# The gate factor of a gated conv-MLP computed tokens-first from split operands and turned, in a one-layer decoder trunk on eight cores

## Chip, cores, metric

One Trainium2 chip, all 8 NeuronCores, one launch. Cores 0 to 3 are on die 0, cores 4 to 7 on die 1. Each core computes 128 of the 1024 tokens, and no core sends anything to another. The metric is the device time of the slowest core in microseconds.

## What is computed

The layer has a recurrent mixer and a sliding-window attention side by side, then a gated conv-MLP, then a gated per-layer embedding. The change lies in the MLP (`D_FF` = 2816, model width 1024, everything float32):

```python
def conv_ffn(u, w_up, conv_w, conv_b, w_down):
    h = u @ w_up
    a, b = h[..., :D_FF], h[..., D_FF:]
    a = causal_depthwise_conv3(a, conv_w) + conv_b
    return (jax.nn.silu(a) * b) @ w_down

h = h + jnp.concatenate([y_hg, y_at], axis=-1) @ w_out[i]
h = h + conv_ffn(rmsnorm(h, g_ffn[i]), w_up[i], conv_w[i], conv_b[i], w_down[i])
gate = jax.nn.sigmoid(rmsnorm(h, g_ple[i]) @ w_ple_gate[i])
h = h + gate * (p[i] @ w_ple_up[i])
return rmsnorm(h, g_final)
```

`b` is the gate factor. Below, a `U` tile is 128 of the 2816 columns that make `a`, a `W` tile 128 of those that make `b`, and a `D` tile 128 rows of `w_down`; there are 22 of each.

## The kernel before

Every engine's stream is written out by hand, with semaphores between them. A core holds its 128 tokens and 2 tokens ahead of them (`OH` = 130) with the features on the partitions: 8 tiles of 128 features.

**Two ways to multiply.** `whole` (L858) and `up_a` (L1110) take float32 operands as they are: the weight tile is stationary and 128 or 130 token columns move; in the profile each such matmul shows as two records. The split way writes an operand as high plus low part in fp32r (`split_high` on ACT, L520: a rounded copy; `split_low` on DVE, L1221: the rest) and adds up three products, high by high, low by high and high by low, with 512 columns moving. V, K, Z, E, D and the final gate weights T go this way.

**Weights** come in units of 512 KB. SP (L430) issues their loads in the order of `UNITS` into a ring of 11 slots, and 3 more from `EXTRA_FROM` on; a slot is used again 14 units later, once `freed` says so: a D when DVE has made its low part, a U or W when PE has used it. D0 to D3 have a place of their own. T has its own buffers.

**The MLP.** After the output projection (L1070), DVE adds the residual (`h1`, L1532) and ACT makes `u2 = g * h1`, not normalised (L666), and squares. The sum of squares gives a column of inverse norms, spread over all partitions by matmuls (L1161, L1162) and copied to `R2`. Then for tile i:
- PE: `up_a(i)` into one of 3 banks, `up_b(i)` (`whole`) into one of 3 others, later `down(i)`, which adds g (128 tokens stationary) by D (512 columns moving) into banks 0 and 1, six matmuls (L1142 to L1144), over all 22 tiles.
- DVE: g(i-1) = factor from PSUM by silu (L1557); `a` scaled by `R2` (L1560); the first tap with the bias (L1562); the low part of g(i-1) (L1566); taps 2 and 3 (L1570, L1573); the low part of D(i+1); every second iteration from 3 on the low part of a T tile (L1580); silu (L1584).
- ACT: the high part of g(i-1) (L685), the sigmoid (L689), the high part of D(i+2) (L520, which waits until it has landed), every second iteration from 2 on the high part of a T tile (L678).

The factor of the norm that `b` lacks is applied per token when the MLP's result is added to `h1` (L1591), so g is made with normalised a and raw b. PE's order in loop i is:

```python
for i in range(LAST_DOWN):              # 18
    if i + UP_LEAD < FT:                # 4
        up_a(i + UP_LEAD)
    if i + GATE_LEAD < FT:              # 3
        up_b(i + GATE_LEAD)
    down(i, 0)
    down(i, 1)
up_b(FT - 1)
```

and then the last four D tiles, first for one half of the columns, then for the other. "Loop i" below is PE's, "iteration i" that of ACT or DVE. PE's loop i waits in `down(i)` for what DVE makes in iteration i+1, and in `up_a(i+4)` for its scaled `a`.

## Time and profile before

| | |
|---|---|
| time, median of 3 runs | 327.52 us (326.93 to 331.71) |
| the profiled execution | 327.44 us |
| its span, slowest core | 325.7 us (core 1) |
| spans of the cores | 324.8 to 325.7 (die 0), 307.1 to 307.7 (die 1) |
| mean granted clock | 0.920 (die 0), 0.994 (die 1) |
| busy, share of core 1's span | PE 97%, weight loads 88%, DVE 56%, ACT 37%, POOL 20% |
| read from HBM per core | 61.15 MB, 189 GB/s over the span |

All eight cores run one program, on different tokens. The granted clock is that of TensorE as a share of 2.4 GHz. A matmul's length in the timeline has a pipelined part in it: what one costs in a stream is the distance from start to start. In a row of the timeline, "[0.79 <-DMA ...]" is the idle time ahead of it and what ended it.

### The profile page before, as it was taken

The page shows a single profiled execution, that of the slowest core. Times are in us where ns is not written, and L with a number is a line of the kernel's source. Part 1 is how long each engine was busy: PE and PEld are TensorE (multiplying, and loading weights), DVE is VectorE, ACT ScalarE, POOL GpSimd, SP SyncE. Part 2 cuts the span into 40 slices and gives each one's busy share as a digit, 9 for nine tenths or more (in the row PEclk, how much of TensorE's full clock was granted, in tenths as well). Part 3 has the DMA queues.
Part 4 walks back from the last instruction along what each step waited for, and adds up shares of the span by engine and source line. Part 5 has one row for each costly group of instructions (what it writes and reads, how often), then busy time and mean ns, then how long its engine had stood idle before and what let it go on. Part 6 is the DMA issues. An engine that isn't in the chain of part 4 may idle for free.

```text
span 325.7 us, 5165 instructions; the slowest of 8 cores (307.1 to 325.7 us)
## 1 busy us (share of the span) xinstructions
PE 317.3 (97%) x2033; PEld 287.2 (88%) x2033; DVE 181.9 (56%) x363; ACT 119.1 (37%) x217; POOL 66.6 (20%) x70
## 2 busy tenths in 40 slices
PE   8999999999999999999999999999999999999991
PEld 7788889878888899889999999999999999999891
DVE  1694874646527285666231588866576475553333
ACT  3966323213303325064433354443424324221142
POOL 2699923005225062210212000000000000000000
PEclk9999999999999999999999998888888888888886
DMA  6999782130000075784999999997987978200001
GB/s 200 305 302 316 253 263 92 46 132 0 0 2 1 0 257 178 239 298 145 287 247 362 340 345 332 293 338 243 287 279 244 304 254 267 99 0 0 2 0 64
DMA packets 17751, 62.01 MB, mean 190 GB/s; under 512 B 2112, under 2 KB 2496, under 8 KB 17728
## 3 DMA queue, kind: packets, MB, share of 16 engines
q1 hardware_dynamic: 17152, 60.31, 57.3%
q10 hardware_dynamic: 576, 1.38, 1.4%
q8 instruction: 16, 0.26, 0.3%
q14 instruction: 7, 0.06, 0.1%
HBM read 61.15 MB, written 0.52 MB: 189 GB/s over the span
## 4 chain that ended last, share of the span: by engine, by line
PE 95%; DMA 2%; ACT 1%; DVE 0%; issue 0%; POOLq 0%; SPq 0%; POOL 0%; ACTq 0%
PE B L858 21%; PE B L1110 14%; PE B L794 5%; PE B L795 5%; PE B L796 5%; PE B L1070 4%; PE B L1142 3%; PE B L1143 3%; PE B L1144 3%; PE B L771 3%; PE B L770 3%; PE B L769 3%; PE B L943 2%; PE B L831 2%; DMA ring<-w_x_in 2%; PE B L759 2%
## 5 line engine op out<-in xcount | busy, mean ns | idle before, releaser
L858 PE MATMUL B<-u,ring 128*128 128x128 f32 x272 | 38.5, 303 | 0.0
L858 PEld LDWEIGHTS B<-u,ring 128*128 128x128 f32 x272 | 37.0, 218 | 0.1
L1110 PEld LDWEIGHTS B<-u,ring 128*128 128x128 f32 x256 | 35.4, 213 | 1.1
L1110 PE MATMUL B<-u,ring 128*128 128x130 f32 x256 | 35.6, 299 | 0.0
L794 PE MATMUL B<-uh,sp_hi 128*128 128x512 f32 (+1 forms) x80 | 30.3, 379 | 0.0
L795 PE MATMUL B<-ul,sp_hi 128*128 128x512 f32 (+1 forms) x80 | 29.8, 373 | 0.0
L796 PE MATMUL B<-uh,sp_lo 128*128 128x512 f32 (+1 forms) x80 | 29.8, 372 | 0.0
L505 POOL TENSOR_TENSOR stats<-stats 128x1 f32<-128x1 f32 x2 | 0.4, 194 | 140.1 <-ACT gated L702 131.5
L520 ACT ACTIVATE sp_hi<-ring 128x1024 fp32r<-128x1024 f32 x20 | 20.9, 1053 | 17.7 <-DMA ring<-w_D_in 8.8
L1221 DVE TENSOR_TENSOR sp_lo<-ring,sp_hi 128x1024 fp32r<-128x1024 f32 x20 | 26.5, 1339 | 0.0
L1557 DVE TENSOR_TENSOR silu<-B,silu 128x128 f32<-128x128 f32 x22 | 6.4, 292 | 33.7 <-PE B L858 33.5
L858 PE MATMUL B<-u_own,ring 128*128 128x130 f32 x192 | 23.7, 277 | 0.0
L858 PEld LDWEIGHTS B<-u_own,ring 128*128 128x128 f32 x192 | 22.3, 190 | 0.2
L459 POOL TENSOR_TENSOR sq_sum<-sq_sum,sq 128x1024 f32<-128x1024 f32 x7 | 19.1, 2729 | 2.0 <-ACT sq L549 2.0
L769 PE MATMUL B<-sp_hi,uh 128*128 128x512 f32 x48 | 19.0, 396 | 0.0
L770 PE MATMUL B<-sp_hi,ul 128*128 128x512 f32 x48 | 19.0, 396 | 0.0
L771 PE MATMUL B<-sp_lo,uh 128*128 128x512 f32 x48 | 19.0, 396 | 0.0
L796 PEld LDWEIGHTS B<-uh,sp_lo 128*128 128x128 f32 x80 | 15.0, 188 | 2.9
L685 ACT ACTIVATE g_hi<-silu 128x128 fp32r<-128x128 f32 x22 | 6.8, 307 | 29.7 <-DVE silu L1557 29.7
L794 PEld LDWEIGHTS B<-uh,sp_hi 128*128 128x128 f32 x80 | 15.1, 188 | 2.7
L795 PEld LDWEIGHTS B<-ul,sp_hi 128*128 128x128 f32 x80 | 15.1, 188 | 2.6
L467 POOL COPY f_own<-Fg 128x128 f32<-128x128 f32 x4 | 8.3, 2080 | 44.1 <-DVE Fg L1324 44.1
(284 smaller groups left out, 662.4 us busy)
## 6 DMA issues: line engine op xcount, KB each, us to landing
ring<-w_W_in SPq DMA_DIRECT2D x17, 512.0 KB, 9.6
ring<-w_U_in SPq DMA_DIRECT2D x16, 512.0 KB, 8.8
ring<-w_D_in SPq DMA_DIRECT2D x14, 512.0 KB, 5.5
ring<-w_O_in SPq DMA_DIRECT2D x8, 512.0 KB, 5.0
gt_raw<-w_T_in SPq DMA_DIRECT2D x8, 512.0 KB, 9.0
ring<-w_x_in SPq DMA_DIRECT2D x7, 512.0 KB, 12.8
ring_extra<-w_U_in SPq DMA_DIRECT2D x6, 512.0 KB, 6.9
ring_extra<-w_W_in SPq DMA_DIRECT2D x5, 512.0 KB, 7.6
```

The costliest lines, as they stand in the source:

```text
L459: nc.gpsimd.tensor_tensor(sq_sum[:, :], sq_sum[:, :], sq[:, k % 2, :], ALU.add).then_inc(s["sq_step"], 1)
L520: nc.scalar.activation(parts(unit)[0], slot(unit), ACT.Copy).then_inc(s["w_hi"], 1)
L769: nc.tensor.matmul(B[t][:, :], uh[:, k, c], wh[:, at], start=False, stop=False)
L770: nc.tensor.matmul(B[t][:, :], ul[:, k, c], wh[:, at], start=False, stop=False)
L771: mm = nc.tensor.matmul(B[t][:, :], uh[:, k, c], wl[:, at], start=False, stop=(k == KT - 1))
L794: nc.tensor.matmul(d, wh[:, c], uh[:, k, at], start=(k == 0), stop=False)
L795: nc.tensor.matmul(d, wh[:, c], ul[:, k, at], start=False, stop=False)
L796: mm = nc.tensor.matmul(d, wl[:, c], uh[:, k, at], start=False, stop=(k == KT - 1))
L858: mm = nc.tensor.matmul(dst, w[:, P * k:P * k + P], rhs(k), start=(k == 0), stop=(k == KT - 1))
L1070: mm = nc.tensor.matmul(B[OUT_BANK[n % 4]][:, 0:OH], slot(("O", n))[:, P * k:P * k + P], yT[:, k, :], start=(k == HH), stop=(k == HH - 1))
L1110: mm = nc.tensor.matmul(B[A_BANK[i % 3]][:, 0:OH], slot(unit)[:, P * k:P * k + P], u2[:, k, :], start=(k == 0), stop=(k == KT - 1))
L1221: nc.vector.tensor_tensor(lo, slot(unit), hi.bitcast(F32), ALU.subtract).then_inc(s["w_lo"], 1)
```

## The change

- **W tiles in the split way, tokens first.** The weights are laid out anew: the 22 column tiles form groups of four (the last of two), and a unit `("W", n)` holds two of the eight feature tiles for all 512 columns of a group (four for 256 columns in the last). ACT makes the high part (`factor_high`), DVE the low part (`factor_low`), the latter over the raw unit in the ring. PE's `factor(n)` holds the tokens stationary (`u2_hi`, `u2_lo`, the split of `g * h1`) and moves 512 columns; it makes six matmuls, all four units of a group into bank 4.
- **Turned.** ACT copies the finished group from bank 4 (`factor_out`) and PE turns one 128x128 tile at a time (`turn_factor`). `factor(n)` for the first unit of a group waits for the copy of the group before.
- **U on normalised activations.** DVE makes `u2 = g * h1 * norm` once, 8 instructions that read the spread norm from PSUM; the scaling of `a` per tile and `R2` are gone. The first tap is on ACT (`first_tap`), the other two on DVE, read from PSUM. PE waits for them before it writes the bank again.
- **Order.** Seven factor parts stand ahead of the loop (four of them before the first U) and 7 is their lead in it; D(i) is loaded in loop i, where it was D(i+2); the T tiles are split in iterations 13 to 20. D's low part is also written over its raw unit, so a D's slot is free when PE has used it.
- Some semaphores are merged.

```diff
-DOWN_SLOTS = 6
-GT_FROM, GT_EVERY = 2, 2
+DOWN_SLOTS = 5
+FACTOR_SLOTS = 4
+GT_FROM, GT_EVERY = 13, 1
 UP_LEAD = 4
-GATE_LEAD = 3
+TURN_LEAD = 2
+FACTOR_LEAD = 7
+FACTOR_TILES = 4
...
-    units += [("U", 0), ("U", 1), ("W", 0), ("W", 1), ("U", 2), ("W", 2), ("U", 3)]
+    units += [("W", n) for n in range(5)] + [("U", 0), ("U", 1), ("W", 5), ("U", 2), ("W", 6), ("U", 3)]
     for i in range(FT):
         units += [("U", i + UP_LEAD)] if i + UP_LEAD < FT else []
-        units += [("W", i + GATE_LEAD)] if i + GATE_LEAD < FT else []
-        units += [("D", i + 2)] if EARLY_DOWN <= i + 2 < FT else []
+        units += [("W", i + FACTOR_LEAD)] if i + FACTOR_LEAD < FT else []
+        units += [("D", i)] if EARLY_DOWN <= i else []
     return units
+def factor_part(n):
+    group, m = divmod(n, FACTOR_TILES)
+    tiles = min(FACTOR_TILES, FT - FACTOR_TILES * group)
+    per = KT // tiles
+    return group, tiles * P, range(per * m, per * m + per)
...
+    free = list(range(SLOTS))
+    for i, unit in enumerate(UNITS):
+        if i == EXTRA_FROM:
+            free = [SLOTS + n for n in range(EXTRA)] + free
+        at = free.pop(0)
+        free.append(at)
...
+        def home(unit, early, main, extra):
+            if unit[0] == "D" and unit[1] < EARLY_DOWN:
+                return early[:, unit[1], :]
+            place = PLACE[AT[unit]]
+            if place >= SLOTS:
+                return extra[:, place - SLOTS, :]
+            at = place * UNIT + (NGAIN if place else 0)
+            return main[:, at:at + UNIT]
         def slot(unit):
-            if unit[0] == "D" and unit[1] < EARLY_DOWN:
-                return wd_early[:, unit[1], :]
-            at = PLACE[AT[unit]] * UNIT
-            if at >= SLOTS * UNIT:
-                return ring_extra[:, PLACE[AT[unit]] - SLOTS, :]
-            at += NGAIN if at else 0
-            return ring[:, at:at + UNIT]
+            return home(unit, wd_early, ring, ring_extra)
+        def low_slot(unit):
+            return home(unit, early_lo, ring_lo, extra_lo)
...
+            elif kind == "W":
+                eng.wait_ge(s["factor_used"], n + 1)
+            elif kind == "D":
+                eng.wait_ge(s["split_used"], SPLIT[unit] + 1)
...
-            if unit[0] == "D" and unit[1] % DOWN_SLOTS >= SPLIT_SLOTS:
-                return ((down4_hi[:, :], down4_lo[:, :]), (down5_hi[:, :], down5_lo[:, :]))[unit[1] % DOWN_SLOTS - SPLIT_SLOTS]
             if unit[0] == "D":
-                return sp_hi[:, unit[1] % DOWN_SLOTS, :], sp_lo[:, unit[1] % DOWN_SLOTS, :]
+                n = unit[1] % DOWN_SLOTS
+                return sp_hi[:, n, :] if n < SPLIT_SLOTS else down4_hi[:, :], low_slot(unit)
+            if unit[0] == "W":
+                return sp_lo[:, unit[1] % FACTOR_SLOTS, :], low_slot(unit)
...
-        A_BANK, B_BANK = (3, 6, 7), (4, 5, 2)
+        A_BANK, FACTOR_BANK, TURN_BANK = (3, 6, 7), 4, (5, 2)
...
+            def factor_high(n):
+                arrived(act, ("W", n))
+                if n >= FACTOR_SLOTS:
+                    act.wait_ge(s["factor_used"], n - FACTOR_SLOTS + 1)
+                nc.scalar.activation(parts(("W", n))[0], slot(("W", n)), ACT.Copy).then_inc(s["factor_hi"], 1)
...
             for n in range(KT):
+                if n < FACTOR_SLOTS:
+                    factor_high(n)
                 act.wait_ge(s["h1_ready"], n + 1)
-                nc.scalar.activation(u2[:, n, :], h1[:, n, :], ACT.Identity,
-                                     scale=vec(G_FFN, n)).then_inc(s["u2_ready"], 1)
+                nc.scalar.activation(u2_hi[:, n, :], h1[:, n, 0:P], ACT.Identity,
+                                     scale=vec(G_FFN, n)).then_inc(s["u2_hi_ready"], 1)
                 nc.scalar.activation(sq2[:, n, :], h1[:, n, :], ACT.Square).then_inc(s["sq2_ready"], 1)
-            for i in range(2):
-                split_high(("D", i))
+            def factor_out(group):
+                cols = factor_part(FACTOR_TILES * group)[1]
+                act.wait_ge(s["factor_used"], min(FACTOR_TILES * group + FACTOR_TILES, FT))
+                if group > 1:
+                    act.wait_ge(s["factor_turned"], FACTOR_TILES * (group - 1))
+                nc.scalar.activation(factor_tok[:, group % 2, 0:cols], B[FACTOR_BANK][:, 0:cols],
+                                     ACT.Copy).then_inc(s["factor_out"], 1)
+            def first_tap(i):
+                act.wait_ge(s["whole_used"], WHOLE[("U", i)] + 1)
+                if i > 1:
+                    act.wait_ge(s["silu_ready"], i - 1)
+                nc.scalar.activation(conv[:, i % 2, :], B[A_BANK[i % 3]][:, 0:P], ACT.Identity, bias=vec(CONV_B, i),
+                                     scale=vec(CONV_W + 2 * FT, i)).then_inc(s["conv_first"], 1)
+            factor_high(4)
+            split_high(("D", 0))
+            factor_out(0)
             for half in range(2):
                 act.wait_ge(s["h1_turned"], half + 1)
                 nc.scalar.activation(h2[:, halves(half)], B[half][:, :], ACT.Copy).then_inc(s["h1_kept"], 1)
+            factor_high(5)
+            split_high(("D", 1))
+            factor_high(6)
+            first_tap(0)
+            factor_high(7)
...
+                if i < FT - 1:
+                    first_tap(i + 1)
+                if i % FACTOR_TILES == FACTOR_TILES - 1 and i < FT - 2:
+                    factor_out(i // FACTOR_TILES + 1)
                 if i < FT - 2:
                     split_high(("D", i + 2))
+                if i + FACTOR_LEAD + 1 < FT:
+                    factor_high(i + FACTOR_LEAD + 1)
...
-            def up_a(i):
+            def up(i):
                 unit = ("U", i)
                 if i >= 3:
-                    pe.wait_ge(s["a_ready"], i - 2)
+                    pe.wait_ge(s["conv_step"], 2 * (i - 3) + 2)
                 elif i == 0:
                     pe.wait_ge(s["y_own"], 2)
-                else:
-                    pe.wait_ge(s["h1_ready"], KT)
                 arrived(pe, unit)
                 for k in range(KT):
                     if i == 0:
@@ -1111,20 +1175,39 @@
                                           start=(k == 0), stop=(k == KT - 1))
                 mm.then_inc(s["whole_used"], 1)
-            def up_b(i):
-                unit = ("W", i)
-                if i >= 3:
-                    pe.wait_ge(s["g_ready"], i - 2)
-                elif i == 2:
-                    pe.wait_ge(s["R2_ready"], 1)
+            def factor(n):
+                group, cols, ks = factor_part(n)
+                wh, wl = parts(("W", n))
+                if n == 0:
+                    pe.wait_ge(s["h1_ready"], KT - 1)
+                elif ks[0] == 0:
+                    pe.wait_ge(s["factor_out"], group)
+                pe.wait_ge(s["factor_lo"], n + 1)
+                for at, k in enumerate(ks):
+                    if n < FACTOR_SLOTS:
+                        pe.wait_ge(s["u2_lo_ready"], k + 1)
+                    c = slice(cols * at, cols * at + cols)
+                    nc.tensor.matmul(B[FACTOR_BANK][:, 0:cols], u2_hi[:, k, :], wh[:, c], start=(k == 0), stop=False)
+                    nc.tensor.matmul(B[FACTOR_BANK][:, 0:cols], u2_lo[:, k, :], wh[:, c], start=False, stop=False)
+                    mm = nc.tensor.matmul(B[FACTOR_BANK][:, 0:cols], u2_hi[:, k, :], wl[:, c], start=False, stop=(k == KT - 1))
+                mm.then_inc(s["factor_used"], 1)
+            def turn_factor(i):
+                group, q = divmod(i, FACTOR_TILES)
+                pe.wait_ge(s["factor_out"], group + 1)
+                if i >= 2:
+                    pe.wait_ge(s["g_ready"], i - 1)
                 else:
-                    pe.wait_ge(s["h1_ready"], KT)
-                whole(unit, B[B_BANK[i % 3]][:, 0:P], lambda k: u2[:, k, 0:P])
+                    pe.wait_ge(s["u2_ready"], KT)
+                nc.tensor.transpose(B[TURN_BANK[i % 2]][:, 0:P], factor_tok[:, group % 2, P * q:P * q + P],
+                                    ident[:, :]).then_inc(s["factor_turned"], 1)
             def turn_h1():
                 pe.wait_ge(s["embed_out"], 2)
+                pe.wait_ge(s["h1_ready"], KT)
...
-            up_a(0)
+            factor(0)
+            factor(1)
...
+            factor(2)
...
+            factor(3)
             turn_h1()
-            up_a(2)
-            up_b(2)
-            up_a(3)
+            factor(4)
+            up(0)
+            up(1)
+            factor(5)
+            turn_factor(0)
+            up(2)
+            factor(6)
+            turn_factor(1)
+            up(3)
             for i in range(LAST_DOWN):
-                if i + UP_LEAD < FT:
-                    up_a(i + UP_LEAD)
-                if i + GATE_LEAD < FT:
-                    up_b(i + GATE_LEAD)
+                up(i + UP_LEAD)
+                turn_factor(i + TURN_LEAD)
+                if i + FACTOR_LEAD < FT:
+                    factor(i + FACTOR_LEAD)
                 down(i, 0)
                 down(i, 1)
-            up_b(FT - 1)
+            turn_factor(FT - 2)
...
+                    if half == 0 and i == LAST_DOWN + 1:
+                        turn_factor(FT - 1)
...
+            def factor_low(n):
+                dve.wait_ge(s["factor_hi"], n + 1)
+                hi, lo = parts(("W", n))
+                nc.vector.tensor_tensor(lo, slot(("W", n)), hi.bitcast(F32), ALU.subtract).then_inc(s["factor_lo"], 1)
+            def u2_low(n):
+                dve.wait_ge(s["u2_hi_ready"], n + 1)
+                nc.vector.scalar_tensor_tensor(out=u2_lo[:, n, :], in0=h1[:, n, 0:P], scalar=vec(G_FFN, n),
+                                               in1=u2_hi[:, n, :].bitcast(F32), op0=ALU.mult,
+                                               op1=ALU.subtract).then_inc(s["u2_lo_ready"], 1)
             for n in range(KT):
                 dve.wait_ge(s["whole_used"], WHOLE[("O", n)] + 1)
                 nc.vector.tensor_tensor(h1[:, n, :], B[OUT_BANK[n % 4]][:, 0:OH], x_own[:, n, :],
                                         ALU.add).then_inc(s["h1_ready"], 1)
+                if n:
+                    dve.wait_ge(s["h1_ready"], n)
+                    u2_low(n - 1)
+                if n < FACTOR_SLOTS - 1:
+                    factor_low(n)
+            dve.wait_ge(s["h1_ready"], KT)
+            u2_low(KT - 1)
+            factor_low(FACTOR_SLOTS - 1)
...
+            factor_low(4)
             dve.wait_ge(s["spread2"], 1)
-            nc.vector.tensor_copy(R2[:, :], B[2][:, 0:OH]).then_inc(s["R2_ready"], 1)
-            dve.wait_ge(s["R2_ready"], 1)
+            for k in range(KT):
+                nc.vector.scalar_tensor_tensor(out=u2[:, k, :], in0=h1[:, k, :], scalar=vec(G_FFN, k), in1=B[2][:, 0:OH],
+                                               op0=ALU.mult, op1=ALU.mult).then_inc(s["u2_ready"], 1)
+            factor_low(5)
             split_low(("D", 0))
+            factor_low(6)
             for i in range(FT + 1):
-                av = a_s[:, i % 2, :]
                 cv = conv[:, i % 2, :]
                 last = silu[:, (i - 1) % 2, :]
+                a = B[A_BANK[i % 3]]
                 if i:
-                    dve.wait_ge(s["conv_step"], 4 * i)
-                    dve.wait_ge(s["whole_used"], WHOLE[("W", i - 1)] + 1)
-                    nc.vector.tensor_tensor(last, B[B_BANK[(i - 1) % 3]][:, 0:P], last, ALU.mult).then_inc(s["g_ready"], 1)
+                    dve.wait_ge(s["silu_ready"], i)
+                    dve.wait_ge(s["factor_turned"], i)
+                    nc.vector.tensor_tensor(last, B[TURN_BANK[(i - 1) % 2]][:, 0:P], last, ALU.mult).then_inc(s["g_ready"], 1)
                 if i < FT:
-                    dve.wait_ge(s["whole_used"], WHOLE[("U", i)] + 1)
-                    nc.vector.tensor_tensor(av, B[A_BANK[i % 3]][:, 0:OH], R2[:, :], ALU.mult).then_inc(s["a_ready"], 1)
-                    dve.wait_ge(s["a_ready"], i + 1)
-                    nc.vector.tensor_scalar(cv, av[:, 0:P], vec(CONV_W + 2 * FT, i), vec(CONV_B, i), ALU.mult,
-                                            ALU.add).then_inc(s["conv_step"], 1)
+                    dve.wait_ge(s["conv_first"], i + 1)
+                    nc.vector.scalar_tensor_tensor(out=cv, in0=a[:, 1:P + 1], scalar=vec(CONV_W + FT, i), in1=cv,
+                                                   op0=ALU.mult, op1=ALU.add).then_inc(s["conv_step"], 1)
                 if i:
                     dve.wait_ge(s["g_hi_ready"], i)
                     nc.vector.tensor_tensor(g_lo[:, (i - 1) % 4, :], last, g_hi[:, (i - 1) % 4, :].bitcast(F32),
                                             ALU.subtract).then_inc(s["g_lo_ready"], 1)
                 if i < FT:
-                    dve.wait_ge(s["conv_step"], 4 * i + 1)
-                    nc.vector.scalar_tensor_tensor(out=cv, in0=av[:, 1:P + 1], scalar=vec(CONV_W + FT, i), in1=cv,
-                                                   op0=ALU.mult, op1=ALU.add).then_inc(s["conv_step"], 1)
-                    dve.wait_ge(s["conv_step"], 4 * i + 2)
-                    nc.vector.scalar_tensor_tensor(out=cv, in0=av[:, 2:P + 2], scalar=vec(CONV_W, i), in1=cv,
+                    dve.wait_ge(s["conv_step"], 2 * i + 1)
+                    nc.vector.scalar_tensor_tensor(out=cv, in0=a[:, 2:P + 2], scalar=vec(CONV_W, i), in1=cv,
                                                    op0=ALU.mult, op1=ALU.add).then_inc(s["conv_step"], 1)
                 if i < FT - 1:
                     split_low(("D", i + 1))
+                if i + FACTOR_LEAD < FT:
+                    factor_low(i + FACTOR_LEAD)
...
-                    nc.vector.tensor_tensor(silu[:, i % 2, :], cv, sgm[:, i % 2, :], ALU.mult).then_inc(s["conv_step"], 1)
+                    nc.vector.tensor_tensor(silu[:, i % 2, :], cv, sgm[:, i % 2, :], ALU.mult).then_inc(s["silu_ready"], 1)
...
+def factor_units(w):
+    units = []
+    for n in range(FT):
+        group, cols, ks = factor_part(n)
+        part = w.reshape(KT, P, F)[ks[0]:ks[-1] + 1, :, FACTOR_TILES * P * group:FACTOR_TILES * P * group + cols]
+        units.append(part.transpose(1, 0, 2).reshape(P, UNIT))
+    return np.ascontiguousarray(np.stack(units))
```

## Rows read from the trace of the kernel before

**Rows 1.** Span and mean granted TensorE clock of cores 1 and 5

```profile
core 1: 325.7 us, clock 0.919
...
core 5: 307.1 us, clock 0.994
```

**Rows 2.** The page, chain that ended last, shares of the span by engine

```profile
PE 95%; DMA 2%; ACT 1%; DVE 0%; issue 0%; POOLq 0%; SPq 0%; POOL 0%; ACTq 0%
```

**Rows 3.** Stretches, core 1: length, busy PE PEld DVE ACT POOL, PEclk, DMA, GB/s

```profile
190.00:195.00 5.00, 5.00 (x45) 5.00 (x45) 4.65 (x13) 2.23 (x4) 0.00 (x0) 0.95 1.00 340
...
240.00:260.00 20.00, 20.00 (x134) 19.16 (x133) 10.94 (x28) 6.45 (x12) 0.00 (x0) 0.81 0.86 285
```

**Rows 4.** Timeline of PE, core 1, an MLP loop: start, us, line, what

```profile
226.16 2.30 PE L1110 MATMUL B<-u,ring 128*128 128x130 f32 x16
228.29 2.30 PE L858 MATMUL B<-u,ring 128*128 128x128 f32 x16
230.33 0.53 PE L1142 MATMUL B<-sp_hi,g_hi 128*128 128x512 f32 x1
230.69 0.43 PE L1143 MATMUL B<-sp_hi,g_lo 128*128 128x512 f32 x1
...
232.00 2.30 PE L1110 MATMUL B<-u,ring 128*128 128x130 f32 x16
```

**Rows 5.** Timeline of PE, core 1, the transposes of h1

```profile
185.27 1.04 PE L1129 MATMUL B<-ident,h 128*128 128x128 f32 x8
```

**Rows 6.** Timeline of PE, core 5, a W tile and its down matmuls

```profile
207.47 1.95 PE L858 MATMUL B<-u,ring_extra 128*128 128x128 f32 x16
209.17 0.48 PE L1142 MATMUL B<-sp_hi,g_hi 128*128 128x512 f32 x1
209.49 0.40 PE L1143 MATMUL B<-sp_hi,g_lo 128*128 128x512 f32 x1
...
210.65 1.95 PE L1110 MATMUL B<-u,ring 128*128 128x130 f32 x16
```

**Rows 7.** SP's issue, and DMA issues of 158:163 and 260:265, us to landing

```profile
161.45 0.33 SPq L430 DMA_DIRECT2D ring<-w_W_in  x1
...
ring<-w_W_in SPq DMA_DIRECT2D x1, 512.0 KB, 13.1
...
ring<-w_D_in SPq DMA_DIRECT2D x1, 512.0 KB, 5.2
```

**Rows 8.** Timeline of ACT, core 5, two conversions that follow each other

```profile
208.26 1.06 ACT L520 ACTIVATE sp_hi<-ring 128x1024 fp32r<-128x1024 f32 x1 [0.79 <-DMA ring<-w_D_in]
209.22 1.04 ACT L678 ACTIVATE gt_hi<-gt_raw 128x1024 fp32r<-128x1024 f32 x1
```

**Rows 9.** Timeline of ACT and DVE, core 1, between two MLP iterations

```profile
196.09 0.29 ACT L685 ACTIVATE g_hi<-silu 128x128 fp32r<-128x128 f32 x1
...
197.01 0.35 DVE L1573 SCALAR_TENSOR_TENSOR conv<-a_s,vecs,conv 128x128 f32<-128x128 f32 x1
...
197.28 1.22 DVE L1221 TENSOR_TENSOR down_lo<-ring,down_hi 128x1024 fp32r<-128x1024 f32 x1
...
199.87 0.29 DVE L1557 TENSOR_TENSOR silu<-B,silu 128x128 f32<-128x128 f32 x1
...
202.96 0.29 DVE L1557 TENSOR_TENSOR silu<-B,silu 128x128 f32<-128x128 f32 x1
```

**Rows 10.** Timeline of ACT, core 1, a full bank copied from PSUM

```profile
151.34 0.60 ACT L641 ACTIVATE probsT<-B 128x512 f32<-128x512 f32 x1 [2.08 <-PE B L957]
```

**Rows 11.** Timeline of ACT, core 1, splits that waited for their D unit

```profile
202.81 1.06 ACT L520 ACTIVATE sp_hi<-ring 128x1024 fp32r<-128x1024 f32 x1 [0.88 <-DMA ring<-w_D_in]
...
207.96 1.06 ACT L520 ACTIVATE sp_hi<-ring 128x1024 fp32r<-128x1024 f32 x1 [1.62 <-DMA ring<-w_D_in]
```

**Rows 12.** Stretches at the kernel's end, core 1, columns as in rows 3

```profile
318.00:319.00 1.00, 0.94 (x8) 0.72 (x6) 0.91 (x2) 0.02 (x1) 0.00 (x0) 0.81 0.00 0
...
321.00:322.00 1.00, 0.00 (x0) 0.00 (x0) 0.01 (x1) 0.02 (x1) 0.75 (x2) 0.50 0.00 0
```

90 lines of the change are left out of this document (41 added, 49 removed).

## The prediction

> **What bounds the kernel now.** First the span and clock of each core: core 1 of die 0 takes 325.7 us at a mean TensorE clock of 0.919, core 5 of die 1 takes 307.1 us at 0.994, with the same work [rows 1]. The time is that of die 0. The run lasted 327.44 us, 1.7 more than its span and 0.1 under the median of the runs shown, so the sum starts at 327.4. Then the chain that ended last: PE is 95% of it [rows 2]. Then the clock by stretch: 1.00 until about 193 us, 0.81 of 2.4 GHz from there on [rows 3]. In the MLP loop PE never idles: U tile 2.13 us, W tile 2.04, six matmuls of `down` 1.67, 5.84 in all [rows 4]. So PE's instruction stream is the bound, and what the change saves on PE counts in full, as long as DMA, ACT and DVE keep PE fed. That is the question here, as all three get more to do or less room.
>
> **PE's own work.** In rows 4 a 512-column fp32r matmul comes every 0.262 us ((232.00 - 230.69) / 5), and the first one after an fp32 stream is 0.10 late. A W tile becomes six of these, 1.57 us, and one transpose; eight transposes take 1.04 [rows 5], so 0.13 each. Saved per tile: 2.04 - 1.57 - 0.13 = 0.34. At the full clock W is 1.70, six matmuls 1.40 (0.232 each) [rows 6], so 0.17 is saved. Six tiles run before the clock falls, sixteen after: 6 x 0.17 + 16 x 0.34 = 6.4 us. Against it stand 0.4 for fp32 to fp32r switches in the prologue (sums, spread and transposes now stand between factor parts), and 0.4 at the start. There ACT converts W3 inside the h1 loop. The unit in W3's place in the load order was issued at 161.45 and took 13.1 us [rows 7], so it lands at 174.6. ACT and DVE work off six h1 steps behind it, and h1(6), for which factor(0) waits, comes at 177.4 instead of 177.1. A later landing costs one for one. The eight normalised `u2` (DVE) lie beside factor(3), the h1 transposes and factor(4), and cost nothing; without that cover they are 8 x 0.35 = 2.8. Net: **-5.6**.
>
> **What is late next: the single factor bank.** Factor parts are accumulated in bank 4, four tiles per group. PE's factor(8) in loop 1 waits for `factor_out(1)`, which ACT reaches in its iteration 3, behind `split_high` of D4 and `factor_high` of W10. In general PE's loop i (i = 1, 5, 9, 13) needs D(i+3) landed and worked through ACT. Before, down(i) asked only for D(i+2), which was loaded ahead of W(i+4); now D(i+3) stands three loops further back in the load order, and a D's slot is held until PE has used it, since its low part is written over it. The ring of 14 reuses a slot 14 units later. Counting the load order from W0 = 0: D4 is unit 21, D8 is 33 and takes the slot of U8 (19), D12 (45) that of U12, D16 (55) that of W18.
>
> The ACT chain behind a D that lands: two big conversions at 0.96 from start to start [rows 8]; from g_hi's start to the end of the last conv step 1.27 (196.09 to 197.36), less one of its two steps, 0.35, as only one stands behind g_lo now [rows 9]; sigmoid, as g_hi, 0.3; first tap, taken as 0.4 (between g_hi's 0.3 and the 0.6 that follows); `factor_out`, like this copy of 128x512 from PSUM, 0.60 [rows 10]. Sum 1.92 + 0.92 + 0.3 + 0.4 + 0.6 = 4.22, less 0.07 that these overlap at their ends: 4.15. In this time PE waits at its factor part with everything behind it queued, `down` too.
> - Loop 1. PE gets to factor(8) at: start 177.4, seven factor parts 9.8, six switches 0.6, sum and spread 1.0, transposes 1.1, four U at the full clock 7.2, making 197.1, plus 0.8 for the part at 0.81; then U4, transpose, factor, down(0), U5, transpose, 2.13 + 0.13 + 1.67 + 1.57 + 2.13 + 0.13: 205.6. D4 lands by throughput: units 19 and 22 landed at 202.8 and 208.0 [rows 11] (ACT waits for them), 1.72 per unit, so unit 21 at 206.2. Plus 4.15 is 210.35: PE waits **4.8** (a shorter backlog would make it 2).
> - Loops 5 and 9. D8 can be issued when up(8) ends. Landing takes 5.2 in that regime [rows 7]; bank free after 0.1 + 5.2 + 4.15 = 9.45. PE has 0.13 + 1.67 + 1.57 + 2.13 + 0.13 = 5.6 to do. Wait **3.8** each, 3.0 to 5 by the latency.
> - Loop 13. D16's slot is free at factor(18) in loop 11, 9.3 before; with another unit just ahead the landing is nearer 6.3: **1.2**.
> Sum 13.6. The other new waits end in time: factor_low is a second 1.22 us piece per iteration, which makes DVE's 3.09 (199.87 to 202.96) [rows 9] into 3.09 - 0.6 (scaling and first tap gone) + 1.22 = 3.7, under PE's loop of 5.5; ACT's two conversions and four small ones come to 3.6. SP is issued past nothing new; it waits for slots in order.
>
> **The tail.** The `gt` splits move from iterations 2, 4, ... 16 to 13, ... 20. With no factor parts from loop 15 on, a PE loop is 2.13 + 0.13 + 0.1 + 1.57 = 3.9, DVE needs 3.7. DVE holds, but enters iteration 20 only with turn(19) in loop 17. From there g_lo(20) is ready after 3.7 + 1.0 = 4.7 and g_lo(21) after 3.7 + 2.6 + 1.0 = 7.3. PE would start down(20, 0) at 3.7 and down(21, 0) at 4.5. Cost **+2.9** (0 if DVE could run ahead, 4.3 at the full clock, where DVE falls behind).
>
> **The clock after a wait.** PE's last work of the kernel is in 318 to 319 us and the granted clock is 0.50 in 321 to 322, against 0.81 [rows 12]. The waits found above come to 3.8 to 4.8 us. What follows one could run at half the clock: from 0 to 3.4 per wait (a whole loop of 5.5 at 0.50 instead of 0.81). I take 1 each, **+3** for three waits.
> The Trainium skill, "TensorE: Matmul & The Clock Gate", section "Why this matters for your kernels", asks for no PE idle gaps between bursts of matmuls, as one sends the clock back to half. The rule speaks against this change; the trace agrees at its end. By the rule the three waits cost something; without it the sum is 338.
>
> **Sum.** 327.4 - 5.6 + 13.6 + 2.9 + 3 = 341.3: **341 us**.
>
> **Rivals.**
> 1. PE stays fed: no wait at the bank and none in the tail. 327.4 - 5.6 = 321.8; at the best value of each term (start and switches free) 321. For it: DVE is 56% busy in all and ACT 37%, and DMA has room at the lower clock. Against it: the row of 5.2 from issue to landing; the point from which it decides is a landing within 5.6 - 4.25 = 1.35 us of the slot's release, below any row. 0.12, half of it over 2% faster, together with a clock that falls less long; this is the case on the other side.
> 2. The waits come, but small: D's latency and ACT's chain at their lower ends (2 + 3 + 3 + 0), tail 1, clock untouched: 327.4 - 5.6 + 8 + 1 = 331. 0.15.
> 3. The granted clock stays at 1.00 on both dies, since PE's stream is broken by waits. Base is then core 5: 307.1 + 1.7. Saved 22 x 0.17 - 0.8 = 2.9; waits 2.8 + 4.5 + 4.5 + 2 (less PE work to cover the same 9.45), tail 4.3, half clock 3: 327. If the waits are missing as well, 306. For it: die 1 shows the full clock under the whole load. Against it: the clock fell at 193, and the new kernel is as dense until 205. 0.12, of which 0.04 for the second part.
> The Trainium skill, same page, section "Part 1: The HAM clock gate", says that a limiter takes a whole die to 13/16 once three of its cores run dense matmuls, and holds it while the load lasts. Core 1's 0.81 agrees; core 5's die ran the same dense stream at 0.994 and doesn't. By the rule die 1 would be slow too, which leaves the time as forecast.
> 4. The change gives no PE saving (part sizes or order not as written): 5.6 more, 347. 0.04.
>
> **How the numbers follow.** The forecast, 334 to 348 with its middle at 341, gets 0.57, rival 2 0.15, rival 1 0.12, rival 3 0.12, rival 4 0.04. A measurement of this kernel tells about 2% from no change, 6.5 us: the lines are 321.0 and 334.1. Faster: 0.06 + 0.04 = 0.10. Within: 0.06 of rival 1, 0.15, 0.08 of rival 3, less 0.02 that reaches over the line, 0.27. Slower: 0.63. For 8 in 10 the range goes from 325 (some of rivals 2 and 3 inside, rival 1 out) to 348.
>
> **What would show it.** Right, if the new profile has PE idle about 4 us ahead of the first matmul of factor(8), (12) and (16), released by ACT's copy from bank 4, and ACT idle until a D lands shortly before; if PE idles ahead of down(20, 0) and down(21, 0) on DVE's g_lo; if the granted clock shows 0.50 behind the waits. A factor part should take 1.4 us at 1.00 and 1.57 at 0.81. Wrong, if ACT never waits for a D by more than PE's 5.6 us, if landings in the loop are far from 5 us, or if die 0's clock stays whole.

## The result, and the profile after

The changed kernel takes 342.75 us at the median of its runs (341.51 to 364.1), the kernel before 328.38 (326.93 to 349.47). The comparison on record gives changed over before as 0.9818, interval 0.9761 to 0.9875: not slower, as I had given 0.63 for, but 1.8% faster, and unclear against the line of 2%. The two statements don't fit each other: that ratio leaves out executions in which one die was slower than the other at a lower clock, such as the profiled one with 325 us on die 0 and 307 on die 1 [rows 1]. What it took in their place has to be worked out backwards: 342.6 over 349.0, the kernel before in its two runs at 348.57 and 349.47, gives 0.982. So my time of 341.3 was 1.5 us off, and my sign is wrong by that comparison. Whether the change saves anything is settled by comparing cores at one clock course.

The cores of the changed kernel's profiled execution (342.08 us), against 325.7 us at 0.919 and 307.1 us at 0.994 in [rows 1]:

```profile
core 2: 335.6 us, clock 0.907
...
core 5: 340.3 us, clock 0.904
...
core 7: 328.2 us, clock 0.970
```

No core is at 325 us or below, and the one with the highest clock takes 21 us more than core 5 did before. From the changed kernel's page: busy time, granted clock in 40 slices, the chain that ended last, and the two groups of PE that wait.

```profile
PE 315.4 (93%) x1847; PEld 275.9 (81%) x1847; DVE 198.5 (58%) x356; ACT 148.9 (44%) x267; POOL 67.4 (20%) x70
...
PEclk9999999999999999999999995886786788888687
...
PE 80%; DMA 8%; ACT 4%; DVE 4%; issue 3%; POOLq 0%; POOL 0%; ACTq 0%; DVEq 0%
...
L1191 PE MATMUL B<-sp_lo,u_hi 128*128 128x512 f32 (+1 forms) x48 | 22.5, 469 | 13.9 <-ACT factor_tok L713 13.9
...
L1225 PE MATMUL B<-sp_hi,g_hi 128*128 128x512 f32 x36 | 17.1, 475 | 3.1 <-DVE g_lo L1676 3.1
```

PE was 95% of the chain [rows 2]; now DMA, ACT and DVE hold 16% between them, and the clock row has single slices of 5 to 7 among its eights. The idle time stands where the bank is taken again: 13.9 us at the first matmul of a factor group, all of it for `factor_out`, and 3.1 us in the tail. (That is core 5, the slowest; the other cores wait at the bank for 9.6 to 16.4 us in all.) The first such wait, core 5's timeline (start, us, engine and line, what, idle time before it):

```profile
202.45 0.27 PE L1204 MATMUL B<-ident,factor_tok 128*128 128x128 f32 x1
...
203.86 1.06 ACT L547 ACTIVATE down_hi<-ring 128x1024 fp32r<-128x1024 f32 x1 [4.90 <-DMA ring<-w_D_in]
204.82 1.04 ACT L692 ACTIVATE sp_lo<-ring 128x1024 fp32r<-128x1024 f32 x1
205.77 0.29 ACT L746 ACTIVATE g_hi<-silu 128x128 fp32r<-128x128 f32 x1
...
206.68 0.31 ACT L750 ACTIVATE sgm<-conv 128x128 f32<-128x128 f32 x1 [0.62 <-DVE conv L1680]
206.90 0.44 ACT L721 ACTIVATE conv<-B,vecs 128x128 f32<-128x128 f32 x1
207.24 0.59 ACT L713 ACTIVATE factor_tok<-B 128x512 f32<-128x512 f32 x1
...
207.88 0.80 PE L1191 MATMUL B<-sp_lo,u_hi 128*128 128x512 f32 x1 [5.16 <-ACT factor_tok L713]
208.47 0.63 PE L1192 MATMUL B<-sp_lo,u_lo 128*128 128x512 f32 x1
208.90 0.63 PE L1193 MATMUL B<-extra_lo,u_hi 128*128 128x512 f32 x1
```

ACT had stood for 4.90 us until D4 landed; then come the two conversions, g_hi, the sigmoid, the first tap and the copy, and PE starts 4.02 us behind the landing. The last two lines show something else: matmuls every 0.43 us, where [rows 4] have 0.262. The stretches of that core say why (length, PE busy, granted clock, DMA share, GB/s):

```profile
195.00:205.00 10.00, 7.72 (x57) 1.00 0.99 317
205.00:210.00 5.00, 2.12 (x5) 0.52 0.96 302
210.00:215.00 5.00, 5.00 (x27) 0.79 0.65 220
215.00:230.00 15.00, 15.00 (x82) 0.82 0.67 196
230.00:240.00 10.00, 7.12 (x26) 0.60 0.60 175
```

### The profile page after: what moved, and what is told of

Same layout as the page of the kernel before. It is cut to its first block, busy times and chain, and to the rows that moved or that the text cites. A ratio compares the mean times of both kernels' runs of the same rounds, so it can differ in the third digit from the quotient of the medians.

```text
span 340.3 us, 4891 instructions; the slowest of 8 cores (328.2 to 340.3 us)
## 1 busy us (share of the span) xinstructions
PE 315.4 (93%) x1847; PEld 275.9 (81%) x1847; DVE 198.5 (58%) x356; ACT 148.9 (44%) x267; POOL 67.4 (20%) x70
## 4 chain that ended last, share of the span: by engine, by line
PE 80%; DMA 8%; ACT 4%; DVE 4%; issue 3%; POOLq 0%; POOL 0%; ACTq 0%; DVEq 0%
DMA ring<-w_D_in 8%; PE B L1174 8%; PE B L925 7%; PE B L861 5%; PE B L862 5%; PE B L863 5%; PE B L1136 4%; PE B L838 3%; PE B L837 3%; PE B L836 3%; PE B L1191 3%; PE B L1192 2%; PE B L1193 2%; PE B L1225 2%; PE B L1226 2%
## 5 line engine op out<-in xcount | busy, mean ns | idle before, releaser
L1174 PEld LDWEIGHTS B<-u,ring 128*128 128x128 f32 x288 | 39.3, 213 | 1.6
L1174 PE MATMUL B<-u,ring 128*128 128x130 f32 x288 | 39.3, 297 | 0.0
L1191 PE MATMUL B<-sp_lo,u_hi 128*128 128x512 f32 (+1 forms) x48 | 22.5, 469 | 13.9 <-ACT factor_tok L713 13.9
L547 ACT ACTIVATE sp_hi<-ring 128x1024 fp32r<-128x1024 f32 x21 | 21.9, 1052 | 25.7 <-DMA ring<-w_D_in 18.4
L1676 DVE TENSOR_TENSOR g_lo<-silu,g_hi 128x128 fp32r<-128x128 f32 x22 | 6.4, 292 | 38.0 <-ACT g_hi L746 37.2
L1191 PEld LDWEIGHTS B<-sp_lo,u_hi 128*128 128x128 f32 x48 | 10.5, 219 | 16.1 <-ACT factor_tok L713 14.9
L1192 PE MATMUL B<-sp_lo,u_lo 128*128 128x512 f32 (+1 forms) x48 | 20.3, 422 | 0.0
L1225 PE MATMUL B<-sp_hi,g_hi 128*128 128x512 f32 x36 | 17.1, 475 | 3.1 <-DVE g_lo L1676 3.1
L1621 DVE TENSOR_TENSOR ring_lo<-ring,sp_lo 128x1024 fp32r<-128x1024 f32 x15 | 18.5, 1232 | 1.8 <-ACT sp_lo L692 1.8
L1336 DVE SCALAR_TENSOR_TENSOR ul<-ring,uh 128x1024 fp32r<-128x1024 f32 x7 | 13.4, 1930 | 7.2 <-ACT uh L569 7.2
## 6 DMA issues: line engine op xcount, KB each, us to landing
ring<-w_U_in SPq DMA_DIRECT2D x18, 512.0 KB, 12.5
ring<-w_x_in SPq DMA_DIRECT2D x7, 512.0 KB, 12.5
```

Source lines behind the costliest of these rows:

```text
L547: nc.scalar.activation(parts(unit)[0], slot(unit), ACT.Copy).then_inc(s["w_hi"], 1)
L1174: mm = nc.tensor.matmul(B[A_BANK[i % 3]][:, 0:OH], slot(unit)[:, P * k:P * k + P], u2[:, k, :], start=(k == 0), stop=(k == KT - 1))
L1191: nc.tensor.matmul(B[FACTOR_BANK][:, 0:cols], u2_hi[:, k, :], wh[:, c], start=(k == 0), stop=False)
L1192: nc.tensor.matmul(B[FACTOR_BANK][:, 0:cols], u2_lo[:, k, :], wh[:, c], start=False, stop=False)
L1225: nc.tensor.matmul(B[half][:, :], g_hi[:, i % 4, :], wh[:, c], start=(i == 0), stop=False)
```

## The experiments

### The kernel before and the changed kernel again

Neither has an edit.

> The kernel before once more, unchanged, so that its cores can be set beside those of the changed kernel at the same granted clock. In the ratio that was measured, the changed kernel's 342.75 us stands against runs of the kernel before near 349 us. Theory A (the difference in sign is a difference of clock course: the kernel before has a die at 0.81 from its start in those runs): any core whose clock falls only at about 193 us takes 325 us again, a core at 0.81 from the start takes 346 to 348, and PE's wait ahead of any matmul stays at zero in both. Theory B (the kernel before has a second cost of its own that the change removes): a core of 346 to 348 us shows PE idle, or shows matmuls that are slower than 0.262 us for 512 fp32r columns at 0.81.

> The changed kernel once more, unchanged. Theory A (the change is slower at equal clock, by the waits): a core with a mean clock of 0.90 to 0.92 takes 335 to 341 us against 325 us of the kernel before at 0.92, a core at 0.81 all along 360 to 363 against 348, a core near 0.97 about 328 against 307. Theory B (equal or faster at equal clock, as the ratio of 0.98 says): the cores of both kernels at the same mean clock agree within 3 us.

Cores of the kernel before, and then of the changed kernel, both on one chip:

```profile
core 4: 325.3 us, clock 0.922
core 5: 327.6 us, clock 0.920
```

```profile
core 4: 336.3 us, clock 0.908
core 5: 341.1 us, clock 0.907
```

The kernel before took 329.43 us, and in seven more executions beside it 348.94 at the median (327.53 to 350.13); the changed kernel 354.06 (345.39 to 364.78). Sorted by clock over 14 executions of the kernel before on this chip and one other, 78 cores near 0.92 have medians of 325.3 and 325.8 us and 22 near 0.84 have 346.9 and 347.6. In the changed kernel, on this chip and on that of the result, cores from 0.90 to 0.92 have medians of 340.0 and 338.8 us, and the six at 0.81 to 0.83 one of 362.4. At either level it is 13 to 16 us slower. The two levels of mean clock differ a little between the kernels because the mean has the stretches at 0.50 in it, which are part of the change's cost. Some executions of this chip make it plain without sorting: the times are 327.7, 328.2 and 329.4 before, with every core at 0.919 to 0.923, and 345.4 and 345.6 after, 5% more. In the profiled ones the clock fell at 194 to 196 us on all cores before; after, at 192 to 194 on six cores and at 217 on two. So the change costs time at one clock course, and theory B of the second expectation, the same time at the same clock, is out.

What the first expectation asked is answered in half. The cores that fell at 194 to 196 us take 325 to 328 us again, as theory A says. No trace of the kernel before with a core at 346 to 348 us was taken, so that such a core has no idle PE and no slow matmuls, and that the ratio of 0.98 is a difference of clock course alone, is argued and not shown. For it: in the kernels of the next sections the cores of the lowest mean clock were at 1.00 until 14 us, at 0.81 until 175, at 1.00 for 20 us and at 0.81 again. A core of 347 us with that course would have a mean of (34 + 313 x 0.81) / 347 = 0.83, an estimate, and 0.831 to 0.842 were measured. Cores near 0.82 or 0.84 are there in both kernels, so the change alone doesn't set the course.

### The copy out of the bank earlier, and the gate weights earlier

```
-                if i % FACTOR_TILES == FACTOR_TILES - 1 and i < FT - 2:   # early copy
+                if i % FACTOR_TILES == 1 and i < FT - 2:
-GT_FROM, GT_EVERY = 13, 1                                                 # early gate weights
+GT_FROM, GT_EVERY = 4, 2
```

> The new kernel with ACT's copy of a finished factor group moved from its iterations 3, 7, 11, 15 (and 19) to 1, 5, 9, 13 (and 17); nothing else. Theory A (the copy stands behind the split of D(i+3), which has not landed): the copy now stands behind D(i+1) only, so PE's four waits ahead of factor(8), (12), (16) and (20), 5.2, 2.9, 3.8 and 2.1 us in core 5's trace, are all under 0.5, and no stretch of the loop is at 0.50 of the clock before 300 us. Time 342.7 less 14 for the waits and 2 to 4 for the clock: 325 to 328. The two waits of 1.5 us at the end stay. Theory B (PE is held by DMA's throughput, and the copy only shows it): the waits move to other instructions of the same loops, and the time stays above 338.

> The new kernel with the gate weights (T) split in ACT's iterations 4, 6, ... 18 instead of 13 to 20. Theory A: DVE is free of them in iterations 20 and 21, so PE's two waits of 1.5 us ahead of the last down tiles go (3.0 us), with the half clock behind them at 310 to 315 (about 1 us more); the four waits at the bank stay within 0.5 of what they were. Time 338 to 340. Rival: the third 1.2 us piece in every second iteration makes DVE late (3.7 plus 1.2 against a PE loop of 4.8 to 5.5) and the time stays at 342 or grows.

> The copy early and the T splits early, together. Theory A: both sets of waits go, PE is busy throughout: 322 to 325 where one die's clock falls at about 193 us, as in the run that the prediction starts from. If the clock is what decides between the kernels (rival 3), then all eight cores stay at 1.00 or all fall, and the time is 310 or over 335. PE's own saving, 5.6 us by the sum, then shows as the difference to the kernel before in runs with the same clock: 3 to 7 us.

Early copy 362.46 us (361.3 to 363.24), early gate weights 363.96 (361.27 to 367.06), both 359.73 (357.58 to 360.8). The kernel before took 349.7 on this chip (334.88 to 351.26), most runs with two or four cores near 0.84, so these times stand beside the changed kernel's 360 to 367 at that course. On cores at 0.81 to 0.83 the medians are 359.6, 359.3 and 355.6 us against the changed kernel's 362.4: a gain of 3, 3 and 7 us, where I had expected 15 to 18, 3 to 5 and 18 to 20. With the early copy PE no longer waits at the bank at all, but something took its place; core 5:

```profile
250.53 0.60 ACT L713 ACTIVATE factor_tok<-B 128x512 f32<-128x512 f32 x1 [8.65 <-PE B L1193]
...
253.85 2.42 PE L1174 MATMUL B<-u,ring 128*128 128x130 f32 x16 [1.78 <-DVE conv L1680]
```

ACT runs tiles ahead of PE. Two iterations earlier it comes to the copy before PE has finished the group, stands for 8.65 us, and behind it stand g_hi and with it the last conv step that frees the up tile's bank: 1.78 us three times and 2.73 once, and with both edits 1.78 four times over. PE's waits from 190 us on come to 11.5 us on core 5 with the early copy, 14.3 with the early gate weights and 8.4 with both. The early gate weights cut the tail's two waits from 1.52 and 1.54 to 0.39 and 0.88. So the bank's waits hang on where the copy stands in ACT's order, the tail's on where the gate weights stand; the one edit only traded its wait for another.

### D loaded two tiles ahead, as in the kernel before

```
-        units += [("D", i)] if EARLY_DOWN <= i else []
+        units += [("D", i + 2)] if EARLY_DOWN <= i + 2 < FT else []
```

> The new kernel with D(i+2) loaded in loop i, as before the change, where it is D(i); ACT's order unchanged. Theory A: D(i+3) then stands one loop further on, no longer three, its slot's predecessor is used well over a loop earlier, and D4 is five or six units earlier in the backlog, so the waits at the bank fall to under 1 us each though the copy stays where it was: 326 to 331. If the place of the copy alone is at fault and not the landing of D, nothing changes: 341 to 344. If U and W units, now pushed back, become late, PE idles ahead of U tiles instead, at 335 or more.

373.68 us (370.64 to 376.07), the slowest of all. On core 0 the waits at the bank stay, 6.58, 4.74 and 3.48 us, and ACT's timeline shows for whom it now waits:

```profile
232.57 1.06 ACT L547 ACTIVATE sp_hi<-ring_extra 128x1024 fp32r<-128x1024 f32 x1 [1.23 <-PE B L1227]
243.68 1.06 ACT L692 ACTIVATE sp_lo<-ring 128x1024 fp32r<-128x1024 f32 x1 [10.05 <-DMA ring<-w_W_in]
```

A D holds its slot until `down` has used it, as its low part is written over it. Loaded two loops earlier it holds it two loops longer, and the W units come late in its place. This order doesn't make up for the late D: I take it that the slots are what is short.

### The copy one iteration earlier, and two banks

```
-                if i % FACTOR_TILES == FACTOR_TILES - 1 and i < FT - 2:   # first kernel
+                if i % FACTOR_TILES == 2 and i < FT - 2:
-GT_FROM, GT_EVERY = 13, 1
+GT_FROM, GT_EVERY = 4, 2
-        A_BANK, FACTOR_BANK, TURN_BANK = (3, 6, 7), 4, (5, 2)             # second kernel
+        A_BANK, FACTOR_BANK, TURN_BANK = (3, 6, 7), (4, 2), 5
...
-                    pe.wait_ge(s["factor_out"], group)
+                    pe.wait_ge(s["factor_out"], group - 1)
...
```

> The changed kernel with ACT's copy out of the factor bank one iteration earlier (at iterations 2, 6, 10, 14 instead of 3, 7, 11, 15; two earlier blocked the convolution) and the gate weights split in iterations 4, 6 ... 18. Theory A (the copy stands behind the conversion of a D that lands late; one iteration less asks for D(i+2) and leaves the convolution of the next up tile ahead of it): waits at the bank under 1 us each, no 1.78 us waits ahead of an up tile, tail 1.3 us, so 13 to 16 us less than the changed kernel at the same clock course: 322 to 325 us on a core whose clock falls near 200 us, 345 to 348 on one at 0.81 all along. Theory B (whatever place the copy has, one bank makes PE wait for ACT): a wait of over 2 us stays ahead of three or four factor parts or up tiles, and the time is within 5 us of the 358 to 360 us that the version with the copy two iterations earlier took.

> The changed kernel with two banks for the factor parts in turn (4 and 2); the turned factors share bank 5 in two places, so that each turn waits for the read of the one before. The copies stay where they are. Theory A (the waits come from the single bank): the waits ahead of factor(8), (12), (16), (20) are gone, since a copy is now needed only by the turn of the next loop, one loop of 5.5 us later than now, against waits of 2 to 5 us; the tail's two waits of 1.5 us stay. 12 to 15 us less than the changed kernel at the same clock course. Theory B (the late landing of D is the cost, whatever the bank): the waits move to the turn of factor tiles 4, 8, 12 and 16 or to down, 2 to 5 us each, and the time stays.

One iteration earlier: 343.57 us at the median, 326.65 at best; two banks: 336.7, 329.38 at best; the kernel before beside them 348.94, 327.53 at best. Near 0.92 the cores' medians are 322.9 and 325.3 us, against 325.3 of the kernel before on the same chip and 340 of the changed one. Every wait at the bank is gone in both. With two banks, on the cores whose clock fell, the wait didn't move to `down` either; what is left on core 2 are 1.78 us at the last turn, 1.30 in the tail and two waits under 0.5. On these cores both follow theory A: the wait is the single bank's, and a late landing of D costs almost nothing once the copy has a loop to spare. On cores 6 and 7 of the two-bank kernel, near the full clock, it is otherwise: PE waits 12.1 and 12.5 us there from 190 us on, in a dozen pieces at the turns and ahead of up tiles, none of them at the factor banks.

The kernel with the earlier copy has, on core 2, the clock course of the kernel before, so PE's work can be compared. The first 20 us and the stretch from there to the end, PE alone, of the kernel before, of this one and of the changed kernel (their clock fell at 194.5, 193.7 and 191.2 us):

```profile
0.00:20.00 20.00, 18.83 (x80) 1.00 0.90 274
20.00:324.00 304.00, 298.03 (x1954) 0.92 0.57 186
```

```profile
0.00:20.00 20.00, 17.36 (x78) 1.00 0.94 264
20.00:323.00 303.00, 293.29 (x1771) 0.92 0.59 187
```

```profile
0.00:20.00 20.00, 18.69 (x82) 1.00 0.89 264
20.00:335.00 315.00, 295.55 (x1767) 0.90 0.56 180
```

The first row of each is needed: the core with the earlier copy waited 1.47 us at 8 us for a high part that ACT makes, so more of its work lies behind 20 us. Over both rows PE does 316.9 us of work before and 310.7 with the earlier copy, 6.2 less (6.6 on core 3, which had no such wait). PE's waits are 1.2 us before and 6.4 here, which gives 324.8 - 6.2 + 5.2 = 323.8; the span is 324.0. An MLP loop of that core:

```profile
214.84 2.31 PE L1174 MATMUL B<-u,ring 128*128 128x130 f32 x16
216.97 0.31 PE L1204 MATMUL B<-ident,factor_tok 128*128 128x128 f32 x1
217.01 0.53 PE L1191 MATMUL B<-sp_lo,u_hi 128*128 128x512 f32 x1
...
218.69 0.43 PE L1225 MATMUL B<-sp_hi,g_hi 128*128 128x512 f32 x1
...
220.26 2.38 PE L1174 MATMUL B<-u,ring 128*128 128x130 f32 x16
```

5.42 us where [rows 4] have 5.84. At the full clock the same kernel gains nothing: its cores near 0.98 take 319.3 us against 307.7 near 1.00 before. Core 5, ACT:

```profile
238.76 1.06 ACT L547 ACTIVATE sp_hi<-ring 128x1024 fp32r<-128x1024 f32 x1 [4.70 <-DMA ring<-w_D_in]
...
258.07 1.06 ACT L547 ACTIVATE sp_hi<-ring 128x1024 fp32r<-128x1024 f32 x1 [4.13 <-DMA ring<-w_D_in]
```

and PE waits 4.17 and 2.42 us for the conv steps behind these, 12.8 us in all. At the full clock PE gets through the loop faster than a D comes in. That this is the slots and not the transfer rate is argued from the kernel with D ahead; an array apart for D's low part, which would show it, was not tried, since there was no room for it.

### Two banks with early gate weights

The two edits above in one kernel.

> The changed kernel with two factor banks, the copies where they were, and the gate weights split in iterations 4, 6 ... 18. Theory A (two banks remove the waits in the loop, and the tail is late only because DVE has the gate weights' splits there): nothing of the 1.8 us wait at the last turn, 1.3 us ahead of the last down tiles, idle time of 3 to 4 us in all after 20 us; PE does 6.3 us less than in the kernel before, so 321 to 323 us on a core whose clock falls at 194 us, 325.3 before: a gain of 0.5 to 1.5% where both dies keep that course. Theory B (splits moved into the loop make DVE late there, as turn and down wait for it): waits of 0.5 us or more at the turns of six or more loops, and 325 us or above.

343.85 us (331.47 to 348.74), the kernel before beside it 333.49 (333.04 to 351.58). This is nearer theory B. The last turn still waits, 1.4 us on cores 0 to 3, and turns and up tiles wait in many loops: from 190 us on, PE waits 12.9 to 16.3 us on each of these four cores and 8.9 to 13.4 on the others; core 0 at 0.990:

```profile
240.00 2.06 PE L1174 MATMUL B<-u,ring 128*128 128x130 f32 x16 [1.18 <-DVE conv L1682]
244.02 0.30 PE L1206 MATMUL B<-ident,factor_tok 128*128 128x128 f32 x1 [1.97 <-DVE silu L1671]
```

In the profiled execution no core fell near 194 us, so the 321 to 323 that I expected there was not put to the test. Most were near the full clock, where D is late, and sharing bank 5 between the turns adds a wait of its own. Near 0.90 this kernel's cores have a median of 333.0 us and those of the kernel before 331.1. I found no version that beats the kernel before in every course; the earlier copy comes nearest, with 322.9 against 325.3 on cores near 0.92.

### What a wait costs beyond itself

```
+            for i in PAUSES:                       # GpSimd; [8] with 10 fills, or [5, 8, 11, 14] with 3
+                pool.wait_ge(s["whole_used"], WHOLE[("U", i + UP_LEAD)] + 1)
+                for n in range(FILLS):
+                    pool.wait_ge(s["att_zero"], 1 + FILLS * PAUSES.index(i) + n)
+                    nc.gpsimd.memset(avT[:, :], 0.0).then_inc(s["att_zero"], 1)
...
+                if i in PAUSES:                    # PE, ahead of the gate tile
+                    pe.wait_ge(s["att_zero"], 1 + FILLS * (1 + PAUSES.index(i)))
```

> The kernel before, with one wait made for PE: GpSimd, idle in the loop, writes zeros over an array that is no longer used ten times, one after the other, once up tile 12 is done, and PE waits for the last of them ahead of the gate tile of loop 8. By GpSimd's short fills of 0.2 to 0.5 us that is one wait of 4 to 5 us. Theory A (the chip grants TensorE half its clock behind a wait of this length, and this is a cost of its own): granted clock about 0.50 for some 10 us from 2 us behind the last matmul, matmuls of 512 columns every 0.43 us there, and a core whose clock fell at 194 us takes the wait plus 3 to 4 us more: 333 to 334 against 325.3. Theory B (the clock behind a wait costs nothing; the changed kernel's lower clock has another reason): 0.81 throughout and 330.

> The kernel before, with about the same idle time of PE in four pieces: three fills of GpSimd ahead of the gate tiles of loops 5, 8, 11 and 14, four waits of 1.1 to 1.5 us, about 5 us in all. Theory A (only long waits bring the half clock; the waits of 1.2 us that stay in the version with the copy one iteration earlier show none): 0.81 throughout, 330 to 331 on a core whose clock fell at 194 us, 3 us less than with the single wait. Theory B (each wait brings the half clock, however short): four stretches near 0.50, and 335 or more.

`FILLS` stands for the 10 or the 3. The kernel with the single wait took 349.8 us (338.78 to 363.73), the one with four 339.26 (328.32 to 353.98), the kernel before beside them 333.49 (333.04 to 351.58). The chip of these runs had its lower clock from earlier on: the kernel before has 331.1 us near 0.90. The single wait was 3.77 us on every core, and cores near 0.90 took 336.9; the four were 1.17 each, 4.68 in all, and took 336.5. PE, core 0, with the single wait:

```profile
246.00:248.00 2.00, 0.30 (x3) 0.81 0.99 254
248.00:250.00 2.00, 0.00 (x0) 0.58 0.93 301
250.00:252.00 2.00, 1.92 (x9) 0.50 0.21 86
252.00:254.00 2.00, 2.00 (x10) 0.50 0.00 0
254.00:256.00 2.00, 2.00 (x7) 0.60 0.25 37
256.00:258.00 2.00, 2.00 (x17) 0.81 1.04 336
```

Core 3, around the first of the four waits:

```profile
241.00:243.00 2.00, 0.87 (x8) 1.00 0.95 244
243.00:245.00 2.00, 1.96 (x17) 1.00 0.98 324
```

Theory A, with a smaller size than I put on it. The single wait costs 5.8 us, 2.0 more than itself, and the 5.2 us of work at 0.50 instead of 0.81 are 2.0. All eight cores show the half clock behind it. The four short ones cost 5.4, 0.7 more than themselves, and no core shows it behind any of them. So the same time is lost in both, but in one piece a third of it is the clock. I had expected 3 us between the two; it was 0.4. The expected 0.81 around the four waits was not put to the test: every core traced with them was back at 1.00, or had never left it, before the first one. The cores that stayed near the full clock give the same picture, 313.8 us with either kernel against 307.7 before, 6.0 and 6.1 more.

How long a wait has to be is not settled by this. In the changed kernel's profile core 0 is at 0.50 behind a wait of 1.60 us and core 2 stays at 0.81 behind one of 1.87; in the two-bank kernel core 3 falls to 0.50 behind the last turn's 1.78 us and core 2, with the same wait, does not.

The Trainium skill, "TensorE: Matmul & The Clock Gate", section "Why this matters for your kernels", asks for no idle gaps of PE between bursts of matmuls, as one sends the clock back to half. The single wait agrees, the four of 1.17 us kept the clock.

## Why the prediction was wrong, point by point

**The start of the sum: wrong, and it is the step that turned the sign.** "The run lasted 327.44 us, 1.7 more than its span and 0.1 under the median of the runs shown, so the sum starts at 327.4", with "0.81 of 2.4 GHz from there on" since 193 us. I took one clock course for the kernel's own. The kernel before has at least four: a core takes 307.7 us near 1.00, 325.3 where it falls at 194 us, 331.1 near 0.90, 347 near 0.84; a time is that of its worst core. From 349 the same kernel time of 342.7 is a gain, from 327.4 a loss of 4.7%. None of my rivals had the base at 349: rival 3 let the clock be better, none let it be worse. That the two runs near 349 had cores near 0.84 is taken from the other chips, where each run of 348.9 to 351.6 us had two or four of them. At equal course the direction is the one I gave (338.8 and 340.0 against 325.3; 362.4 against 347).

**PE's own work: right, 0.6 to 1.0 too little.** Net -5.6 predicted, -6.2 and -6.6 measured at the same course. Turn and factor take 1.72 us at 0.81 (1.70 predicted), and the loop gains 0.42 instead of 0.34, as `down` comes behind fp32r matmuls and no longer starts 0.10 late. That is 1.3 over sixteen tiles, so 0.3 to 0.7 of it went elsewhere; where was not looked into.

**The single bank: right in place; its size depends on the core.** 13.6 predicted, 13.9 measured on core 5, the slowest. Over the eight cores it is 9.6 to 16.4, and cores 2 and 3, whose clock fell at 191 us as I had assumed, have 10.3 and 9.6, with a first wait of 2.4 and 3.6 us. So the agreement on core 5 is partly luck. One by one it was, on core 5, 4.8, 3.8, 3.8 and 1.2 against 5.16, 2.88, 3.75 and 2.06. The chain behind the landing took 4.02 us (4.15 predicted), a D 5.1 from issue to landing (5.2). Both ends of the first wait came 2.5 to 3 us earlier than I had them, so its length held there, with PE still at 1.00: it was at the bank at 202.7 instead of 205.6, the copy done at 207.9 instead of 210.35. The two-bank kernel shows the cause: without this dependency the waits at the bank are gone.

**The tail: right.** 2.9 predicted, 1.52 + 1.54 = 3.1 measured where the clock is 0.81, and 1.3 once the gate weights are split early. On core 7, at the full clock, it was 4.4, where I had said 4.3.

**The clock after a wait: the right mechanism, too small.** 3 predicted for three waits. Core 2 of the changed kernel does 18.69 + 295.55 = 314.2 us of work, 3.6 more than core 2 with the earlier copy (310.7), and its clock fell only 2.5 us earlier. Core 5 does 315.4 us of work. It fell at 216 us instead of 194, with 12 us of work at 1.00 in between; by loops of 4.84 us there (two-bank kernel, core 6) and 5.42 at 0.81 I estimate these at 1.5 us less, which leaves 315.4 - (310.7 - 1.5) = 6.2 us for the half clock. Core 5 then adds up, from core 2 of the kernel before, to 324.8 - 6.2 - 1.5 + 16.9 + 6.2 = 340.2, and took 340.3.

**The number.** 341.3 against 342.75 is closer than its terms. The half clock cost 3 us more than I gave it on core 5, and 1.5 us from the later fall of its clock and 0.6 of PE's own work came off unforeseen.

**The rivals.** 1 and 2 are out: PE isn't fed, and the waits are not small. 3 came half true on core 7 (0.970, 328.2 us; I had said 327), but not on the slowest core. 4 is out by the 6.2 us of work saved. Of my signs of being wrong, one came in part: on die 0, cores 0 and 1 kept 1.00 until 221 us, but for the half clock behind the first wait.

## What to carry to other kernels

Before a sum is started from a profiled execution, ask which clock course it had, and give the other courses a place among the rivals: here they lie 18 and 22 us apart, the change 13 to 16. A bank that one engine fills and another empties is only as good as that other engine's worst queue position: its copy stood behind a conversion that waited for a transfer, and one iteration earlier was right where two were too many. A low part written over its own staging slot saves the array, but makes the slot busy until the last reader, and loading D earlier did not mend that here. And before two stretches of a profile are compared from a fixed time on, check that both kernels have done the same work by then.
